# Four projection units on the scaled input ahead of the shift, with the shift as a bias

### What does this kernel compute?

```python
mod = silu(c) @ w_cond + b_cond            # c: one vector of 1024; w_cond: 1024 x 6144
shift_m, scale_m, gate_m, shift_f, scale_f, gate_f = split(mod, 6)
h = rmsnorm(x, g_mix_pre) * (1.0 + scale_m) + shift_m
q, k, v, u = split(h @ w_in, 4)            # 512 columns each, 8 heads of 64
attn = stick_breaking_attention(heads(q), heads(k), heads(v))
mix = concat([attn, pooling_mixer(u)]) @ w_out
x = x + gate_m * rmsnorm(mix, g_mix_post)
# then a gated feed-forward, and the second block (mixer and feed-forward)
```

### What was edited?

The first four units (q0, k0, v0, q1) no longer wait for the shift. They run on the scaled input xa = xn * amix, in `mixh` and `mixl` (tiles 0 to 3 as soon as the first half of the scale is there, tiles 4 to 7 after the second). The shift's part of their result, one number per output column, is worked out on TensorE from the weights in place and added as a bias when the bank is read. w_cond's scale is loaded as two half-width sets of four transfers, with x in two halves ahead of them and two weight units behind each; the shift's eight tiles come last, the last of them multiplied by TensorE directly. From the fifth unit (k1) on, the units use h1 as before, made from xa plus the shift. Heads 0 and 1 have one unit each in between, not two. Further on, the first output unit is taken apart and moved ahead of the last heads' values and pooling maps, and at two joints the matmuls with the high part wait only for the high part.

```diff
-BETWEEN = [("q1", "k1"), ("v1", "u0"), ("q2", "k2"), ("v2", "u1"), ("q3", "k3"), ("v3",), ("u2",), ("u3",)]
+EARLY = 4
+BETWEEN = [("v1",), ("u0",), ("q2", "k2"), ("v2", "u1"), ("q3", "k3"), ("v3",), ("u2",), ("u3",)]
...
 # DMA queue
-            sp.dma_start(x[:, :, :], xin[:, :, :]).then_inc(s_x, 16)
-            for at in range(2 * KT):
-                load_cond(FIRST_COND[at], at % RING)
-            for u in range(RING):
-                load_in(u)
+            sp.dma_start(x[:, 0:4, :], xin[:, 0:4, :]).then_inc(s_x[0], 16)
+            sp.dma_start(x[:, 4:KT, :], xin[:, 4:KT, :]).then_inc(s_x[1], 16)
+            for i in range(4):
+                load_scale(0, i)
+            load_in(0)
+            load_in(1)
+            for i in range(4):
+                load_scale(1, i)
+            load_in(2)
+            load_in(3)
+            for n in range(KT):
+                load_cond(KT + n, n)
...
 # TensorE
+            def with_high(j, oh, k, c):
+                w = slice(k * P, (k + 1) * P)
+                pe.matmul(PR[:, j, c], whi[:, j, w], oh[:, k, c], start=k == 0, stop=False)
+                pe.matmul(PR[:, j, c], wlo[:, j, w], oh[:, k, c], start=False, stop=False)
+            def with_low(j, ol, k, c):
+                return pe.matmul(PR[:, j, c], whi[:, j, k * P:(k + 1) * P], ol[:, k, c], start=False, stop=k == KT - 1)
+            def early_first():
+                for u in range(2):
+                    pe.wait_ge(hi_ready, u + 1)
+                    for k in range(4):
+                        pe.wait_ge(*xa_high(k))
+                        early(u, whi, mixh, k, start=k == 0)
+                pe.wait_ge(lo_ready, 1)
+                for k in range(4):
+                    early(0, wlo, mixh, k)
+                for k in range(4):
+                    pe.wait_ge(xa_low, k + 1)
+                    for u in range(2):
+                        early(u, whi, mixl, k)
+                pe.wait_ge(lo_ready, 2)
+                for k in range(4):
+                    early(1, wlo, mixh, k)
+            def early_second():
+                for us in ((0, 1), (2, 3)):
+                    for k in range(4, KT):
+                        pe.wait_ge(*xa_high(k))
+                        for u in us:
+                            early(u, whi, mixh, k)
+                for u in range(EARLY):
+                    for k in range(4, KT):
+                        early(u, wlo, mixh, k)
+                for u in range(EARLY):
+                    if u == EARLY - 1:
+                        mod_direct(KT - 1)
+                        mod_part(0, range(KT), 15)
+                    for k in range(4, KT):
+                        pe.wait_ge(xa_low, k + 1)
+                        early(u, whi, mixl, k, stop=k == KT - 1)
+            def shift_rows(u):
+                pe.wait_ge(shift_ready, 2)
+                for k in range(KT):
+                    if u == 2 and k == 4:
+                        shift_columns(0)
+                    for part in (whi, wlo):
+                        mm = pe.matmul(AX[0:2, 3 - u // 2 * 2, 0:2 * P], shifts[:, k, :], part[:, u:u + 2, k * P:(k + 1) * P],
+                                       start=k == 0 and part is whi, stop=k == KT - 1 and part is wlo,
+                                       skip_group_check=True)
+                mm.then_inc(unit_used, 2)
...
-            sumsq(0)
-            mod_direct(8)
-            mod_direct(9)
-            mod_first(0)
-            mod_first(1)
+            sumsq(range(KT))
+            mod_part(1, range(4), 4)
+            early_first()
+            early_unit(2, range(4))
+            early_unit(3, range(4), between=lambda: mod_part(1, range(4, KT), 8))
+            early_second()
+            shift_rows(0)
+            shift_rows(2)
-            first_pair()
-            in_unit(2)
+            in_unit(EARLY)
             scores(0)
             v_turn(0)
...
+                if h == HEADS - 1:
+                    out_high(OUT_K[:2])
                 values(h)
...
+            out_high(OUT_K[2:4])
             pool_map(3)
-            out_first()
+            out_high(OUT_K[4:6])
+            out_low(OUT_K[:6])
+            out_high(OUT_K[6:])
+            out_low(OUT_K[6:])
...
 # first tiles of the feed-forward (the mixer's, with h3h and h3l, alike)
-                    pe.wait_ge(*h_low(e, k))
+                    pe.wait_ge(hh_ready, KT + KT * e + k + 1)
...
-                        mm = strip(j, h2h, h2l, 0, k, PR[:, j, :], c, k == 0, k == KT - 1)
+                        with_high(j, h2h, k, c)
+                    pe.wait_ge(*h_low(e, k))
+                    for j in range(3):
+                        mm = with_low(j, h2l, k, c)
...
 # VectorE, the start
-            for n in list(range(8)) + [10, 11, 12]:
-                mod_unit(n)
...
-            make_h()
+            for i in range(4):
+                mod_scale(0, i)
+            dve.wait_ge(s_x[0], 16)
+            dve.wait_ge(r_ready, 1)
+            norm_x(0)
+            scale(0)
+            norm_x(1)
+            norm_x(2)
+            dve.wait_ge(mod_ready, 1)
+            xa(1)
+            norm_x(3)
+            xa(3)
+            for k in range(4):
+                xa_lower(k)
+            for i in range(4):
+                mod_scale(1, i)
+            dve.wait_ge(s_x[1], 16)
+            for k in range(4, KT - 1):
+                norm_x(k)
+            scale(1)
+            norm_x(KT - 1)
+            dve.wait_ge(mod_ready, 2)
+            for n in range(4):
+                mod_unit(KT + n)
+            for k in range(4, KT):
+                xa_lower(k)
+            for n in range(4, 7):
+                mod_unit(KT + n)
+            dve.wait_ge(msum_done, 3)
+            dve.tensor_scalar(mod[:, 0:KT], PR[:, 3, 0:KT], 1.0, None, ALU.mult).then_inc(mod_ready, 1)
...
+            for k in range(3):
+                h1_lower(k)
+            rows(0)
+            h1_lower(3)
+            columns(0)
+            whole_q(0)
+            rows(2)
...
```

More of the change, by code:

```diff
@@ L195, in phase_a @@
             t.update(ql=a("ql", [P, 2, T], F32R), kl=a("kl", [P, 2, T], F32R),
-                     pfix=a("pfix", [P, 16]))
+                     pfix=a("pfix", [P, 16]), shifts=a("shifts", [P, KT, 2], F32R), bias=a("bias", [P, 8]))
             return t.values()
-        (mix1, h1h, h1l, xn, mixh, mixl, cond, macc, att, late, az, sp_, sph, spl, qh, kh, vT, vtok, pw, padA, padB, padC, pooled, wp,
-         ql, kl, pfix) = region(phase_a)
+        (mix1, h1h, xn, h1l, mixh, mixl, cond, macc, att, late, az, sp_, sph, spl, qh, kh, vT, vtok, pw, padA, padB, padC, pooled, wp,
+         ql, kl, pfix, shifts, bias) = region(phase_a)
         def phase_f(a):
@@ L268, in hybrid_blocks @@
         cond_in = [sem(f"cond_in{j}") for j in range(RING)]
-        s_vec, s_con, s_att, s_wp, s_sel, s_x, s_wdt, s_out, out_ready = map(
-            sem, ("s_vec", "s_con", "s_att", "s_wp", "s_sel", "s_x", "s_wdt", "s_out", "out_ready"))
+        s_vec, s_con, s_att, s_wp, s_wdt, s_out, out_ready = map(
+            sem, ("s_vec", "s_con", "s_att", "s_wp", "s_wdt", "s_out", "out_ready"))
+        s_x = [sem(f"s_x{e}") for e in range(2)]
         s_keep, s_back, wd_zero, dtt_ready, dtr_done = map(sem, ("s_keep", "s_back", "wd_zero", "dtt_ready", "dtr_done"))
         hi_ready, lo_ready, unit_used, cond_used = map(sem, ("hi_ready", "lo_ready", "unit_used", "cond_used"))
-        cvec_ready, mod_ready, msum_done, full_ready, direct_used, h1_vector, h1_scalar = map(
-            sem, ("cvec_ready", "mod_ready", "msum_done", "full_ready", "direct_used", "h1_vector", "h1_scalar"))
+        cvec_ready, mod_ready, msum_done, shift_ready, bias_ready, scale_step = map(
+            sem, ("cvec_ready", "mod_ready", "msum_done", "shift_ready", "bias_ready", "scale_step"))
+        xa_scalar, xa_vector, xa_low, xa_full, h1_ready = map(sem, ("xa_scalar", "xa_vector", "xa_low", "xa_full", "h1_ready"))
+        rows_taken, bias_done, q_whole, direct_used = map(sem, ("rows_taken", "bias_done", "q_whole", "direct_used"))
         sq_ready, sq_used, ss_ready, ln_ready, r_ready = map(sem, ("sq_ready", "sq_used", "ss_ready", "ln_ready", "r_ready"))
@@ L333, in bank, with cond_taken, in_bank, xa_high @@
             return PR[:, SUMS.index(("A0", m) if kind == "A1" else name) % 4, :]
[L335 to L348, removed]
+        def cond_taken(at):
+            return (direct_used, 1) if at == 2 * KT - 1 else (cond_used, at + 1 - (at >= 2 * KT))
+        def in_bank(u):
+            return {2: PR[:, 2, :], 3: AX[:, 2, :], EARLY: PR[:, 3, :]}.get(u, PR[:, u % 2, :])
+        def xa_high(k):
+            return (xa_vector, (1, 3).index(k) + 1) if k in (1, 3) else (xa_scalar, (0, 2, 4, 5, 6, 7).index(k) + 1)
         def h_low(q, k):
@@ L382, in load_unit, with load_cond, load_scale @@
                 sp.dma_start(raw[:, j, 0:src.shape[-1]], src).then_inc(raw_in[j], 16)
[L384 to L393, removed]
```

(242 more changed lines are left out.)

88 lines of the change are left out of this document (26 added, 62 removed).

### Where does the old version spend its time?

One profiled execution on the slowest core, in us unless ns is written; L12 is line 12 of the kernel. 1 busy time (PEld: TensorE's weight loads), 2 busy tenths in 40 slices (PEclk: granted clock), 3 DMA queues, 4 the chain that ended last, 5 costly groups with the idle time before them and its releaser, 6 DMA issues.

```text
span 1726.9 us, 22044 instructions
## 1 busy us (share of the span) xinstructions
PE 1689.9 (98%) x8046; PEld 1375.3 (80%) x8046; DVE 736.3 (43%) x1120; ACT 708.9 (41%) x952; POOL 786.3 (46%) x612
## 2 busy tenths in 40 slices
PE   4999999999999999999999999999999999999998
PEld 3777798888888889888888888887888788888887
DVE  4576835111110036567778778676114222222002
ACT  2665545222233345434534545445223444333232
POOL 0533244444447653533443443445444444444763
PEclk8999999999999999999999999999999999999999
DMA  8544322332223323432323232322333232332332
GB/s 314 189 154 149 132 83 72 102 97 95 87 74 93 93 84 126 125 110 93 110 86 110 96 100 98 98 86 89 104 104 126 89 95 87 97 97 72 93 91 74
DMA packets 54132, 184.61 MB, mean 107 GB/s; under 512 B 5904, under 2 KB 8208, under 8 KB 53680
## 3 DMA queue, kind: packets, MB, share of 16 engines
q1 hardware_dynamic: 54064, 183.67, 33.3%
HBM read 179.39 MB, written 4.26 MB: 106 GB/s over the span
## 4 chain that ended last, share of the span: by engine, by line
PE 93%; DVE 3%; DMA 1%; ACT 1%; issue 1%; SPq 0%; DVEq 0%; ACTq 0%
PE PR L549 26%; PE PR L553 26%; PE PR L550 26%; PE PR L563 2%; PE PR L564 2%; PE PR L565 2%; PE AX L947 1%; DMA cond<-wcond 1%; DVE macc L1612 1%; PE AX L681 1%; PE AX L951 1%; PE AX L576 1%; PE AX L707 1%; PE AX L936 1%; PE AX L691 1%
## 5 line engine op out<-in xcount | busy, mean ns | idle before, releaser
L489 POOL TENSOR_TENSOR wlo<-raw,whi 128x512 fp32r<-128x512 f32 (+1 forms) x600 | 780.1, 1325 | 888.8 <-ACT whi L1075 888.7
L1075 ACT ACTIVATE whi<-raw 128x1024 fp32r<-128x1024 f32 x288 | 301.9, 1052 | 153.4 <-PE PR L553 132.3
L549 PE MATMUL PR<-h3h,whi 128*128 128x512 f32 x608 | 245.5, 404 | 0.0
L550 PE MATMUL PR<-h3l,whi 128*128 128x512 f32 x608 | 240.4, 395 | 0.0
L553 PE MATMUL PR<-h3h,wlo 128*128 128x512 f32 x608 | 154.1, 395 | 0.0
L549 PE MATMUL PR<-h4h,whi 128*128 128x512 f32 x351 | 139.4, 397 | 0.0
L550 PE MATMUL PR<-h4l,whi 128*128 128x512 f32 x351 | 138.6, 395 | 0.0
L553 PEld LDWEIGHTS PR<-h3h,wlo 128*128 128x128 f32 x608 | 114.2, 188 | 27.7
L549 PEld LDWEIGHTS PR<-h3h,whi 128*128 128x128 f32 x608 | 114.3, 188 | 26.6 <-issue 1.2
L550 PEld LDWEIGHTS PR<-h3l,whi 128*128 128x128 f32 x608 | 114.4, 188 | 26.4 <-issue 1.0
L549 PE MATMUL PR<-h2h,whi 128*128 128x512 f32 x320 | 126.7, 396 | 0.0
(11 more groups left out here) (328 smaller groups left out, 2979.7 us busy)
## 6 DMA issues: line engine op xcount, KB each, us to landing
raw<-w SPq DMA_DIRECT2D x224, 512.0 KB, 3.5
cond<-wcond SPq DMA_DIRECT2D x48, 512.0 KB, 4.6
raw<-w SPq DMA_DIRECT2D x32, 384.0 KB, 3.1
raw<-w SPq DMA_DIRECT2D x32, 320.0 KB, 2.9
abc_a<-acum_rows SPq DMA_DIRECT2D x8, 512.0 KB, 4.0
abc_b<-acum_rows SPq DMA_DIRECT2D x8, 512.0 KB, 4.1
x<-xin SPq DMA_DIRECT2D x1, 2048.0 KB, 9.9
x_keep<-x SPq DMA_DIRECT2D x1, 2048.0 KB, 7.3
```

The costliest lines, as they stand in the source:

```text
L489: ins = pool.tensor_tensor(wlo[:, j, a:a + n], raw[:, j, a:a + n], whi[:, j, a:a + n], ALU.subtract)
L549: pe.matmul(bank, whi[:, j, w], oh[:, k0 + k, :], start=first and i == 0, stop=False)
L550: pe.matmul(bank, whi[:, j, w], ol[:, k0 + k, :], start=False, stop=False)
L1075: act.activation(whi[:, j, :], raw[:, j, :], ACT.Copy).then_inc(hi_ready, 1)
```

### How fast was the old version?

| | |
|---|---|
| time, median of 3 runs | 1729.86 us (1729.25 to 1730.1) |
| time of the profiled execution | 1728.74 us |
| its span | 1726.9 us |
| TensorE busy | 1689.9 us, 98% of the span |
| VectorE, ScalarE, GpSimd busy | 736.3, 708.9, 786.3 us |
| TensorE busy in 20 to 30, 30 to 40, 40 to 50 us | 8.74, 0.71, 8.12 us of 10 |
| granted TensorE clock in the same stretches | 0.86, 0.50, 0.50 |
| DMA share in the same stretches | 0.94, 0.90, 0.57 |
| TensorE's waits at the attention's end, for the last head's weights and the last pooled group | 0.7 and 1.0 us |

### What happened to the run time?

The kernel needs nearly the same time, 0.3% less.

The changed kernel takes 1724.67 us (median of 10 runs, 1722.89 to 1726.85) against 1730.05 us in the same runs: 5.4 us less, ratio 0.997 with a 95% interval of 0.9961 to 0.9978. The forecast was 14 us less.

The account below looks back on a forecast made before the run. It took the input modulation, a chain of waits through transfers and VectorE, to bound the kernel where the change acts. From 1729.9 us, 12 us (start) and 2 us (later reordering) came off: about 1716 us, range 1708 to 1723 us.

Parts of the forecast that it names:

- the new start: From the input modulation to the first scores: two more units done by then, 11 + 1 us gained.
- the later part: Mixer's entry and attention's end: reordered high and low parts recover part of a 2.1 us wait and smaller ones, about 2 us.
- The start of the early units: Input modulation: starting on half of the scale gives normalised, scaled tiles at about 21 us, 24 us earlier.
- The work ahead of the first scores: Before the first scores: five units 28 us, extra column sums about 5 us, the shift's 32 row sums perhaps 4 us.
- Waits of 6 us on top, and scores near 64 us: Before the first scores: waits for the scale's second half and the shift add 6 us to 58 us.
- VectorE's queue: Start: one queue delays bias and first scores some 15 us more, time about 1732 us; within 0.2% 0.05, slower 0.04.
- One unit between is enough in the first two heads: First two heads: one unit, not two, between them and their weights; judged by late heads, where it suffices without a gap.

### Why the prediction failed

The forecast was 14 us: 12 by the new start and 2 by the later part. The direction was right, the size was not: measured were 5.4 us. The main cause is measured: while the early units run, GpSimd's low parts of the weights slow VectorE, and VectorE decides when the second half of the scale is there. With the low parts of the first four units left out the kernel was 10.2 us faster than before, not 5.4; with GpSimd working on as many columns of other tiles instead, the gain fell back to 5.8 us.

- **The start of the early units, forecast for about 21 us.** Nearly right: 22.41 us. The scaled tiles do come 23 us ahead of the old first unit.
- **The work ahead of the first scores: 28 us of units, about 5 us of column sums, perhaps 4 us of row sums.** About right. The column sums of the early stretch take 4.5 us together (1.05 + 1.68 + 1.79), the row sums with the first bias columns 4.3 us (57.88 to 62.20).
- **Waits of 6 us on top, and scores near 64 us: this is the step that failed.** They started at 70.15 us. VectorE's queue had been named as the risk, but was priced by an operation with no GpSimd beside it, 1.28 us for 1024 columns. In the changed kernel GpSimd makes the low parts of four units between 21.68 and 36.70 us, just when VectorE makes low parts and sums the scale, all with both inputs in SBUF. A low part (`mixl`, 512 columns) took 1.17 us and not 0.68, a step of the sum (`macc`) 1.21 us on average and not 0.81. The second half of the scale was summed at 38.9 us; with GpSimd's work left out at 33.1 us. Of the 6.15 us by which the scores came later than forecast, 4.05 us are this (70.15 against 66.10 us) and 1.4 us are the later beginning; where the other 0.7 us went was not traced.
- **The trace of before had the clue.** In its old start GpSimd's first low parts came after VectorE had folded w_cond, so the rows of that stretch showed undisturbed operations only. But late in the attention, where GpSimd's subtractions run from 185.41 to 189.15 us, the same fold takes 2.12 us and, behind them, 1.28 us, in the chain of waits of the kernel before:

```profile
185.89 2.12 DVE macc L1612
188.11 2.13 DVE macc L1612
190.34 1.28 DVE macc L1612
```

- **One unit between is enough in the first two heads: this step failed too, by less.** From the scores of head 0 to those of head 3 took 54.35 us before; without two units of 5.6 us that would be 43.1 us, and it is 44.90 us after (70.15 to 115.05). With the low parts left out it is 44.88 us as well, and there TensorE waits for `sph`, ScalarE's high part of the softplus values:

```profile
87.85 0.44 PE L795 MATMUL AX<-sph,late 128*128 128x384 f32 x1 [0.51 <-ACT sph L1336]
...
102.16 0.45 PE L795 MATMUL AX<-sph,late 128*128 128x384 f32 x1 [0.29 <-ACT sph L1336]
```

  VectorE folds four tiles of w_cond, again slowed by GpSimd (7.11 us for the four in head 1), before it masks the next head's scores. So 1.8 us went back here. In the changed kernel's own trace TensorE ran at half its clock between 72 and 76 us instead and had no such wait. But in the run with extra matmuls at the start the clock stayed at its upper level from 62 to 122 us, and the stretch took 44.88 us again, with waits of 0.53 and 0.30 us for `sph`. So the loss is not the clock's alone: without the half clock the waits for `sph` leave the stretch as long. How much of that is GpSimd's slowing of the folds was not tried.
- **A lower clock, not foreseen.** In the profiled execution after the change the stretch from head 3's to head 4's scores took 22.98 us, and 21.30 us before: 1.7 us. The values of head 2 ran at half the clock:

```profile
118.00:120.00 2.00, 2.00 (x18) 1.87 (x17) 1.89 (x3) 0.00 (x0) 0.00 (x0) 0.98 0.87 242
120.00:122.00 2.00, 2.00 (x3) 0.64 (x4) 0.96 (x4) 1.17 (x2) 0.00 (x0) 0.50 0.95 336
```

  (stretch: length, then busy time and count of TensorE, its weight loads, VectorE, ScalarE, GpSimd; granted clock, DMA share, GB/s). The traces of three other kernels with the new start (the low parts left out, other tiles subtracted, TensorE kept busy) do not have this fall at that place, so the new start does not bring it of itself. Whether other executions of the changed kernel have it, no trace shows.
- **The later part, about 2 us.** Right, a little low: put into the kernel before by itself, it gave 2.8 us (1.0 to 4.2 by the interval of the ratio). Besides the waits that the forecast named, it filled one of 1.0 us at the feed-forward's first tiles.

The sum over the profiled executions closes: 11.2 us of units moved ahead, less 5.1 us of later first scores, less 1.8 us in heads 0 to 2, less 1.7 us of clock, plus 2.7 us between head 4's scores and the end, is 5.3 us, the difference of the spans (1726.9 and 1721.6 us).

The rival explanation is that TensorE's half clock from 24 to 32 us and from 41 us on cost the gain. For the first stretch it did not hold: with extra matmuls that kept the clock up from 20 to 36 us TensorE's second half began 20.83 us after VectorE's first `xn`, as without them, and the kernel took 1723.27 us, ratio 0.9965 to before, against 0.997. The second stretch stays untested, as the clock was at half there in that run too; by the first nine matmuls of the second half, 3.83 us against 2.79 us at the upper level with the low parts left out, it is worth about 1 us. And with VectorE no longer slowed, the clock of the first stretch can count: VectorE then had the second half of the scale 5.8 us sooner, and TensorE began on it only 3.7 us sooner. Leaving the low parts out and keeping the clock up together was not tried.

The Trainium skill's page "SBUF — State Buffer", section "Who interferes with whom", states the contention of two-input VectorE instructions with GpSimd reads. The numbers of this case agree with it (0.68 us alone, 1.17 us beside GpSimd).

### What carries over to other kernels?

When a change moves work of one engine to an earlier time, price it beside what the other engines will be doing then, not by rows from a stretch where they were idle; here the same VectorE operation cost 0.68 or 1.17 us depending on GpSimd alone. Starting TensorE 23 us sooner was worth about 2.6 us (and about 7.4 us, 10.2 less the later part's 2.8, with the low parts left out), as the second input it needs came from an engine whose queue had become the new chain: read which engine the chain would run through after the change. Whether an engine is slowed by another or waits for it is best told by two runs: one that leaves the suspected work out, and one that puts the same load back on tiles that nobody uses.

### What did the runs show of the hardware?

- VectorE's `scalar_tensor_tensor` on 128x512 float32 with two SBUF inputs (`mixl`): 0.68 us alone, 1.17 us beside GpSimd's subtraction in the changed kernel. GpSimd's 128x256 subtraction, where other tiles were subtracted: 0.75 us beside `xn` and `mixh`, and 1.17 us beside `mixl`. Even `tensor_scalar` with one SBUF input went from 0.48 to as much as 0.96 us (`mixh` and the first `macc` operation of the second half, without and with GpSimd's work).
- TensorE's granted clock fell to its lower level of 1.2 GHz also where the trace shows no idle time ahead of it. In two traces the fall comes right behind a row of 16 single-column sums: after 119.9 us in the changed kernel and after 52 us with the low parts left out. With TensorE kept busy it comes at about 56.7 us, 1.2 us behind such a row. In the changed kernel the sums that end at 56.9 us were followed by no fall, so this is an observation and no rule, and nothing was tried on it.
